# Moving adaLN weight tiles, a small S5 product and a second group of moving columns in a two-layer trunk kernel

## The chip, the cores and the metric

One Trainium2 chip, one of its cores. The metric is the device time of one execution in microseconds (us), the median of three runs; less is better.

## The reference, cut to what matters

A trunk of two residual layers over x (1 x 512 tokens x 1024), with a conditioning vector c. Both layers take six 1024-wide modulation vectors ("adaLN": shift, scale, gate for the mixer and for the FFN) from c.

```python
c_act = jax.nn.silu(c)
for i in range(DEPTH):                                   # DEPTH = 2
    mod = (c_act @ ada_w[i] + ada_b[i])[:, None, :]
    sh_m, sc_m, gt_m, sh_f, sc_f, gt_f = jnp.split(mod, 6, axis=-1)
    hn = rms_norm(h, norm_mix_w[i]) * (1.0 + sc_m) + sh_m
    h = h + gt_m * mixer(hn)          # layer 0: gated DeltaNet beside S5; layer 1: stick-breaking attention
    hn = rms_norm(h, norm_ffn_w[i]) * (1.0 + sc_f) + sh_f
    h = h + gt_f * swiglu(hn, ffn_w_in[i], ffn_w_out[i])
return rms_norm(h, final_norm_w)

# the S5 half of layer 0 (32 groups of 16 channels, 64 complex states each)
bb_re = f_re[..., None] * br - f_im[..., None] * bi
bb_im = f_re[..., None] * bi + f_im[..., None] * br
bu    = einsum('blgh,gph->lbgp', uf, bb)                 # real and imaginary
x     = scan over time of  x = a * x + bu
y     = Re(C x) + d_skip * uf
y     = gelu(y);  y = y * sigmoid(y @ glu_w + glu_b)
```

Everything is float32.

## The kernel before

Five instruction streams are written out by hand (SP issues the DMAs, PE is TensorE, ACT is ScalarE, DVE is VectorE, POOL is GpSimd), each in a fixed order, tied by semaphores. There is no planner: an instruction that waits holds back everything written after it on its engine. Large products are float32 made of three products of rounded parts (lines 478 to 480), with weights that SP loads into two `raw` slots, that ACT rounds into `whi` and whose rest DVE writes into `wlo` (`lo`, line 1632).

The order in layer 0, up to its output projection, is this.

- **Start.** x is transposed and normed. For parts 0 and 1 of the modulation (shift and scale of the mixer) DVE multiplies 16 preloaded tiles of `ada_w` by an element of `c_act` and accumulates them (`ada0_tile`, lines 1611 and 1614: tile n = 8 part + t), PE sums over partitions (`mod_parts`, line 554), then DVE and ACT write the eight normed tiles `hn_hi`, `hn_lo`, and PE begins the input projection with them. After these, and after `lo(1, 1)`, DVE waits for the S5 matrices (`bc_in`), computes `bb_re`, `bb_im` (lines 1769 to 1774), and from them the rows `wt_re`, `wt_im` (lines 1728 to 1730), then `lo(2, 0)`, which PE's next weight slot needs.
- **Parts 2 to 5** of the modulation, 32 tiles of 512 KB, come through two buffers `ada0_in`. SP issues the load of tile n only when DVE has used tile n - 2 (`sp.wait_ge(ada_used, n - 1)`). DVE runs the tiles in pairs between its other work.
- **Delta rule.** Each product of the list `GDN_STAGES` is done for four heads in turn, in a ring of four PSUM banks: a bank is filled again only when DVE or ACT has drained what was in it. `gr` is PE's line 756; DVE turns it into `dec` (line 1900), ACT exponentiates that and then drains `gr` itself, and the transposes `kt` and `vt` (line 743) wait for that drain. Then follow `lt` (drained at line 1911), `at` (line 1917), the S5 output `y`, and the products `l`, `d2`, `x1`, `d4`, `x2`, `d8t`, `x3` (lines 743 and 746; `onto`, line 1941, adds x1, x2 and x3 into X).
- **The S5 output.** PE writes y in eight rounds r of four lanes: per lane a product of `m_in` with a group's `u_rows` (line 781), then two with the states (784, 787). The second and third write into the same columns. In the rounds 0 to 6 the first is 2 x 64 columns wide, and the next round starts over (`start=True`) in the second 64. ACT drains the four banks into `u_rows` (line 1357). SP then stores `u_rows` to `y_dram` with eight DMAs (line 411), waits until all are stored, and loads it back in another layout into `y_s5` with four DMAs (line 417). ACT waits for `y_in`, applies GELU (line 1365) and copies to `ys_hi` (line 1366), and only after that, in its own order, drains `d8t` into `DbT`, which PE's `x3` reads. The GLU projection (`four_blocks(10, B_GLU, ...)`, lines 478 to 480 with `ys_hi`) stands behind `x3` on PE.

In ACT's stream the order is:

```python
            for hd in range(NH):
                drain("d4", hd, Da)
            act.wait_ge(y_in, 64)
            step(act.activation(y_s5[:, :, :, :], y_s5[:, :, :, :], ACT.Gelu_apprx_tanh))
            act.activation(ys_hi[:, :, :], y_s5[:, :, :, :].rearrange("p k j c -> p k (j c)"), ACT.Copy)\
               .then_inc(ys_hi_done, 1)
            for hd in range(NH):
                drain("d8t", hd, DbT)
```

Of the kernel before, what the change touches and what calls it, by code (L numbers as in the profile page):

```python
# [22 lines left out]
P = 128  # L23
# [52 lines left out]
def trunk(nc, x, c, ada_w, ada_b, norm_mix_w, norm_ffn_w, ffn_w_in, ffn_w_out, hy_w_in, hy_conv_w,  # L76
# [4 lines left out]
    with ctx:  # L81
# [250 lines left out]
        def _(sp):  # L332
# [16 lines left out]
            def ada0_tile(part, t):  # L349

                n = 8 * part + t
                if n >= 18:
                    sp.wait_ge(ada_used, n - 1)
                src = ada_w[0].rearrange("(p t) n -> p t n", t=8)[:, t, part * D:(part + 1) * D]
                sp.dma_start(ada0_in[n % 2][:, :], src).then_inc(ada0_ld[n % 2], 16)
# [45 lines left out]
            for s in range(2):  # L401
                load_slot(10 + s, s, cols(s5_glu_w[0], 256 * s, k=4)(s))
            for t in range(8):
                ada0_tile(4, t)
            for t in range(2):
                ada0_tile(5, t)
            for i in range(SC):
                if i == 0:
                    for q in range(4):
                        wait_drained(sp, "y", q)  # L410
                sp.dma_start(y_dram[i].rearrange("(g h) c -> h g c", h=GH),
                             u_rows[i * GH:(i + 1) * GH, :, :]).then_inc(y_out, 16)
            for t in range(2, 4):
                ada0_tile(5, t)
            sp.wait_ge(y_out, 128)
            for t in range(4):
                sp.dma_start(y_s5[:, t, :, :],
                             y_dram[:, t * P:(t + 1) * P, :].rearrange("i p c -> p i c")).then_inc(y_in, 16)
            for t in range(4, 8):
                ada0_tile(5, t)  # L420
            with sp.Fori(0, 2) as i:
# [53 lines left out]
        def _(pe):  # L475
# [296 lines left out]
            def lanes(r):  # L772
                for n, (_, b, _) in enumerate(slots):
                    i, par = 8 * (n // 2) + r, n % 2
                    yield bank[b][:, r * NC:], slice(64 * par, 64 * par + 64), i, 2 * i + par

            for r in range(8):
                wide = 2 if r < 7 else 1
                for o, rows, i, g in lanes(r):

                    pe.matmul(o[:, 0:wide * NC], m_in[:, g, :],  # L781
                              u_rows[:, g:g + wide, :].rearrange("p a c -> p (a c)"), start=True, stop=False)
                for o, rows, i, g in lanes(r):
                    pe.matmul(o[:, 1:NC], v_re[rows, i, 1:SC + 1, :], s_re[rows, i, 0:NC - 1],
                              start=False, stop=False)
                for o, rows, i, g in lanes(r):
                    last = pe.matmul(o[:, 1:NC], v_im[rows, i, 1:SC + 1, :], s_im[rows, i, 0:NC - 1],
                                     start=False, stop=True)
                    if r == 7:
                        last.then_inc(gdn_done, 1)  # L790
# [758 lines left out]
        def _(dve):  # L1549
            count = [0]  # L1550

            def step(ins):

                count[0] += 1
                ins.then_inc(dve_step, 1)
                dve.wait_ge(dve_step, count[0])
# [153 lines left out]
            last.then_inc(pw_done, 1)  # L1710
            dve.wait_ge(pw_done, 1)
            pr = pw_re[:, 0:SC, :][:, ::-1, :].rearrange("p k i -> p i k")
            pi = pw_im[:, 0:SC, :][:, ::-1, :].rearrange("p k i -> p i k")
# [49 lines left out]
            lo(1, 1)  # L1763

            dve.wait_ge(bc_in, 16 * 4)
            f_re = f_co[:, 0, :].unsqueeze(2).to_broadcast([P, PAIRS, GH])
            f_im = f_co[:, 1, :].unsqueeze(2).to_broadcast([P, PAIRS, GH])
            t0 = bb_t[:, :, :]
            step(TTO(t0, b_im[:, :, :], f_im, MUL))
            step(TTO(bb_re[:, :, :], b_re[:, :, :], f_re, MUL))  # L1770
            step(TTO(bb_re[:, :, :], bb_re[:, :, :], t0, SUB))
            step(TTO(t0, b_re[:, :, :], f_im, MUL))
            step(TTO(bb_im[:, :, :], b_im[:, :, :], f_re, MUL))
            TTO(bb_im[:, :, :], bb_im[:, :, :], t0, ADD).then_inc(bb_done, 1)
            dve.wait_ge(bb_done, 1)

# [109 lines left out]
            TS(k_minus[:, :, :], k_gain[:, :, :], -1.0, None, MUL).then_inc(k_cols, 1)  # L1886
            for t in range(2):
                ada0_tile(4, t)
# [13 lines left out]
            for hd in range(NH):  # L1902
                src, free = product("kt", hd)
                dve.tensor_copy(k_tok[:, hd, :, :], src).then_inc(free, 1)
            for t in range(2, 4):
                ada0_tile(4, t)
# [7 lines left out]
            for hd in range(NH):  # L1914
                src, free = product("at", hd)
                wait_drained(dve, "lt", hd)
                TTO(attnT[:, hd, :, :], src, dec[:, hd, :, :], MUL).then_inc(free, 1)
            for t in range(4, 6):
                ada0_tile(4, t)
# [4 lines left out]
            lo(11, 1, 1024)  # L1924
            for t in range(6, 8):
                ada0_tile(4, t)
            dve.wait_ge(scan_done, 1)
# [15 lines left out]

            for t in range(2):
                ada0_tile(5, t)
            onto("x1", X, ADD)
            for t in range(2, 4):
                ada0_tile(5, t)
            for hd in range(NH):
                src, free = product("d4t", hd)  # L1950
                dve.tensor_copy(DaT[:, hd, :, :], src).then_inc(free, 1)
            for t in range(4, 6):
                ada0_tile(5, t)
            onto("x2", X, ADD)
            for t in range(6, 8):
                ada0_tile(5, t)
            mod_parts(2, 4)
# [404 lines left out]
```

## Time and profile before

| | |
|---|---|
| time, median of 3 runs | 1417.69 us (1417.52 to 1418.36) |
| the profiled execution's own time | 1417.69 us |
| span, first to last instruction | 1416.1 us |
| PE busy, share of the span | 1357.8 us, 96% |
| DVE busy | 742.0 us, 52% |
| ACT busy | 507.5 us, 36% |
| POOL busy | 140.9 us, 10% |
| mean granted TensorE clock | 0.97 of full speed |

A busy PE is not PE at its peak, since matmuls are pipelined. Times in the rows are microseconds from the span's start. A plain float32 product has two records for each `matmul` call, a transpose has one. "SPq" rows are DMA issues by SP. The other 1.6 us of the time lie around the span.

### The profile page before, as it was taken

Reading aid. Unit: us, or ns where it says so; the run is one execution under the profiler, and the core shown is the slowest. Engines: PE = TensorE matmul, PEld = TensorE weight load, DVE = VectorE, ACT = ScalarE, POOL = GpSimd, SP = SyncE. Lnnn points to the kernel's source line nnn. Section 1 sums busy time; section 2 is a strip of 40 time slices with the busy share of each in tenths; the row PEclk is TensorE's granted clock in tenths of the full one; section 3 lists DMA queues with packets and bytes.
Section 4 is the critical chain, followed back from the end, with each engine's and each line's share of the span. In section 5 each row is a group of like instructions: output and inputs, shape, how many; then the busy total and the mean of one; then the engine's idle time right before and its main releaser. Section 6 shows DMA issues by size and latency. Waiting matters only on the chain.

```text
span 1416.1 us, 17787 instructions
## 1 busy us (share of the span) xinstructions
PE 1357.8 (96%) x6949; PEld 1147.8 (81%) x6949; DVE 742.0 (52%) x801; ACT 507.5 (36%) x586; POOL 140.9 (10%) x216
## 2 busy tenths in 40 slices
PE   6899999999989999999999999999979999999997
PEld 6688888999778888888887888887768888888886
DVE  5889858675575553336654343444473333333343
ACT  5354633333332231132223264565342322222232
POOL 4307975000000000000000000000000000000000
PEclk9899999999989999999998999999989999999999
DMA  9384644610346752436623212210233323433222
GB/s 316 128 149 140 183 122 121 177 40 22 96 143 194 241 194 68 117 105 222 212 81 108 82 58 69 82 45 23 81 92 95 89 77 88 129 93 93 81 75 78
DMA packets 201635, 163.14 MB, mean 115 GB/s; under 512 B 25517, under 2 KB 191626, under 8 KB 199530
## 3 DMA queue, kind: packets, MB, share of 16 engines
q1 hardware_dynamic: 198352, 136.24, 33.5%
q0 software_dynamic: 2720, 25.99, 5.1%
q8 instruction: 40, 0.66, 0.2%
q10 hardware_dynamic: 506, 0.12, 0.1%
q14 instruction: 17, 0.14, 0.0%
HBM read 157.21 MB, written 4.19 MB: 114 GB/s over the span
## 4 chain that ended last, share of the span: by engine, by line
PE 88%; DVE 6%; ACT 2%; issue 1%; DMA 1%; SPq 0%; DVEq 0%; ACTq 0%
PE banks L478 24%; PE banks L480 24%; PE banks L479 24%; PE banks L746 4%; PE banks L1010 1%; PE banks L554 1%; PE banks L1037 1%; PE banks L572 1%; DMA ada_first<-in_ada_w_dram 1%; DVE ada_acc L1614 1%; PE banks L527 1%; PE banks L1028 1%; PE banks L1027 1%; PE banks L781 1%; DVE wlo L1632 1%
## 5 line engine op out<-in xcount | busy, mean ns | idle before, releaser
L478 PE MATMUL banks<-hn_hi,whi 128*128 128x512 f32 x992 | 392.9, 396 | 9.5 <-DVE hn_lo L1664 5.0
L479 PE MATMUL banks<-hn_lo,whi 128*128 128x512 f32 x992 | 389.7, 393 | 0.0
L480 PE MATMUL banks<-hn_hi,wlo 128*128 128x512 f32 x992 | 389.4, 393 | 0.0
L1632 DVE TENSOR_TENSOR wlo<-raw,whi 128x2048 fp32r<-128x2048 f32 (+3 forms) x107 | 227.8, 2130 | 125.3 <-ACT whi L1205 65.4
L1211 ACT ACTIVATE whi<-raw 128x2048 fp32r<-128x2048 f32 (+1 forms) x66 | 123.1, 1865 | 314.4 <-PE banks L480 314.2
L478 PEld LDWEIGHTS banks<-hn_hi,whi 128*128 128x128 f32 x992 | 188.8, 190 | 52.3 <-issue 11.4
L480 PEld LDWEIGHTS banks<-hn_hi,wlo 128*128 128x128 f32 x992 | 188.5, 190 | 40.0
L479 PEld LDWEIGHTS banks<-hn_lo,whi 128*128 128x128 f32 x992 | 188.9, 190 | 38.6
L478 PE MATMUL banks<-ff_hi,whi 128*128 128x512 f32 x416 | 164.1, 394 | 0.0
L479 PE MATMUL banks<-ff_lo,whi 128*128 128x512 f32 x416 | 162.9, 392 | 0.0
L480 PE MATMUL banks<-ff_hi,wlo 128*128 128x512 f32 x416 | 162.8, 391 | 0.0
L2046 DVE TENSOR_TENSOR tmp<-tmp,banks 128x512 f32<-128x512 f32 x44 | 30.3, 689 | 210.4 <-PE banks L480 210.4
L2018 DVE SCALAR_TENSOR_TENSOR h<-banks,mod,h 128x512 f32<-128x512 f32 (+1 forms) x46 | 34.5, 750 | 131.2 <-PE banks L480 131.1
L480 PEld LDWEIGHTS banks<-ff_hi,wlo 128*128 128x128 f32 x416 | 78.7, 189 | 16.6
L478 PEld LDWEIGHTS banks<-ff_hi,whi 128*128 128x128 f32 x416 | 78.7, 189 | 16.3 <-DVE wlo L1632 0.3
L479 PEld LDWEIGHTS banks<-ff_lo,whi 128*128 128x128 f32 x416 | 78.7, 189 | 16.1
L1416 ACT ACTIVATE tmp<-banks 128x512 f32<-128x512 f32 x44 | 26.3, 598 | 131.5 <-PE banks L480 131.5
L1205 ACT ACTIVATE whi<-raw 128x2048 fp32r<-128x2048 f32 (+3 forms) x43 | 69.8, 1629 | 7.2 <-PE banks L480 7.2
L2054 DVE SCALAR_TENSOR_TENSOR ada_acc<-ada_in,c_act,ada_acc 128x3072 f32<-128x3072 f32 x16 | 54.6, 3413 | 0.0
L2338 POOL DMA_DIRECT2D ada_in<-in_ada_w_dram x16 | 8.5, 532 | 451.8 <-DVE ada_acc L2054 302.8
L1614 DVE SCALAR_TENSOR_TENSOR ada_acc<-ada_in,c_act,ada_acc 128x1024 f32<-128x1024 f32 x28 | 42.8, 1527 | 16.3 <-DMA ada_in<-in_ada_w_dram 15.3
L1231 ACT ACTIVATE sq<-h 128x512 f32<-128x512 f32 x24 | 15.1, 630 | 70.7 <-DVE h L2018 70.7
(435 smaller groups left out, 1745.5 us busy)
## 6 DMA issues: line engine op xcount, KB each, us to landing
raw<-in_ffn_w_in_dram SPq DMA_DIRECT2D x88, 512.0 KB, 5.0
ada_in<-in_ada_w_dram POOLq DMA_DIRECT2D x16, 1536.0 KB, 6.3
ada_in<-in_ada_w_dram SPq DMA_DIRECT2D x32, 512.0 KB, 4.6
raw<-in_ffn_w_out_dram SPq DMA_DIRECT2D x32, 384.0 KB, 3.9
raw<-in_sb_w_in_dram SPq DMA_DIRECT2D x24, 512.0 KB, 4.1
raw<-in_hy_w_in_dram SPq DMA_DIRECT2D x20, 512.0 KB, 6.1
raw<-in_ffn_w_out_dram SPq DMA_DIRECT2D x32, 320.0 KB, 3.6
ada_first<-in_ada_w_dram SPq DMA_DIRECT2D x8, 1024.0 KB, 16.0
```

Of the source, the lines that this page charges most:

```text
L478: pe.matmul(o, lh, rh, start=first, stop=False)
L479: pe.matmul(o, lh, rl, start=False, stop=False)
L480: return pe.matmul(o, ll, rh, start=False, stop=last)
L746: product(name, hd, lambda o, c_: pe.matmul(o, l[:, hd, c_, :], r[:, hd, c_, :], start=True, stop=True))
L1205: act.activation(whi[s][:, 0:width], raw[s][:, 0:width], ACT.Copy).then_inc(hi_done, 1)
L1211: act.activation(whi[s][:, 0:width], raw[s][:, 0:width], ACT.Copy).then_inc(hi_done, 1)
L1416: act.activation(tmp[0][:, :], bank[2 * s], ACT.Silu).then_inc(gate_act, 1)
L1614: STT(acc[:, :], src, c_act[:, t:t + 1], acc[:, :], MUL, ADD)\
L1632: TTO(wlo[s][:, 0:width], raw[s][:, 0:width], whi[s][:, 0:width].bitcast(F32), SUB)\
L2018: STT(h[:, m, :], bank[b], mod[:, bass.ds(gate + m, 1)], h[:, m, :], MUL, ADD)\
L2046: TTO(tmp[1][:, :], tmp[0][:, :], bank[2 * s + 1], MUL).then_inc(up_mul, 1)
L2054: STT(ada1_acc[:, :], ada1_in[s][:, :], c_act[:, bass.ds(i * 2 + (s - 2), 1)], ada1_acc[:, :], MUL, ADD).then_inc(ada_used, 1)
```

## The change

It has four edits. SP issues all of `ada0` parts 4 and 5 ahead of the stores of y. The first product of each lane in a round of y has the 64 columns of its own group alone. The block that makes `bb_re` and `bb_im` moves ahead in DVE's stream, from behind `lo(1, 1)` to behind the powers (`pw_done`), ahead of the first adaLN tiles. And the pairs of adaLN tiles of parts 4 and 5 each move one place ahead in DVE's stream: four tiles instead of two stand ahead of the wait for `gates`, and none behind the additions of x2.

```diff
@@ SP
-            for t in range(8):
-                ada0_tile(4, t)
-            for t in range(2):
-                ada0_tile(5, t)
+            for part in range(4, 6):
+                for t in range(8):
+                    ada0_tile(part, t)
             for i in range(SC):
...
                 sp.dma_start(y_dram[i].rearrange("(g h) c -> h g c", h=GH),
                              u_rows[i * GH:(i + 1) * GH, :, :]).then_inc(y_out, 16)
-            for t in range(2, 4):
-                ada0_tile(5, t)
             sp.wait_ge(y_out, 128)
             for t in range(4):
                 sp.dma_start(y_s5[:, t, :, :],
                              y_dram[:, t * P:(t + 1) * P, :].rearrange("i p c -> p i c")).then_inc(y_in, 16)
-            for t in range(4, 8):
-                ada0_tile(5, t)
@@ PE
-                    yield bank[b][:, r * NC:], slice(64 * par, 64 * par + 64), i, 2 * i + par
+                    yield bank[b][:, r * NC:(r + 1) * NC], slice(64 * par, 64 * par + 64), i, 2 * i + par
             for r in range(8):
-                wide = 2 if r < 7 else 1
                 for o, rows, i, g in lanes(r):
-                    pe.matmul(o[:, 0:wide * NC], m_in[:, g, :],
-                              u_rows[:, g:g + wide, :].rearrange("p a c -> p (a c)"), start=True, stop=False)
+                    pe.matmul(o, m_in[:, g, :], u_rows[:, g, :], start=True, stop=False)
@@ DVE
             dve.wait_ge(pw_done, 1)
+            dve.wait_ge(bc_in, 16 * 4)
+            ...  (the six products and sums of bb_re, bb_im, moved as they are)
+            dve.wait_ge(bb_done, 1)
...
             lo(1, 1)
-            dve.wait_ge(bc_in, 16 * 4)
-            ...
-            dve.wait_ge(bb_done, 1)
@@ DVE, adaLN tiles
             TS(k_minus[:, :, :], k_gain[:, :, :], -1.0, None, MUL).then_inc(k_cols, 1)
-            for t in range(2):
+            for t in range(4):
                 ada0_tile(4, t)
...  (after the copies of kt)
-            for t in range(2, 4):
+            for t in range(4, 6):
                 ada0_tile(4, t)
...  (after at)
-            for t in range(4, 6):
+            for t in range(6, 8):
                 ada0_tile(4, t)
...  (after lo(11))
-            for t in range(6, 8):
-                ada0_tile(4, t)
+            for t in range(2):
+                ada0_tile(5, t)
...  (ahead of x1)
-            for t in range(2):
+            for t in range(2, 4):
                 ada0_tile(5, t)
             onto("x1", X, ADD)
-            for t in range(2, 4):
+            for t in range(4, 6):
                 ada0_tile(5, t)
...  (after d4t)
-            for t in range(4, 6):
+            for t in range(6, 8):
                 ada0_tile(5, t)
             onto("x2", X, ADD)
-            for t in range(6, 8):
-                ada0_tile(5, t)
             mod_parts(2, 4)
```

## Rows read from the trace of the kernel before

**Rows 1.** The page: the chain that ended last, shares by engine.
```profile
PE 88%; DVE 6%; ACT 2%; issue 1%; DMA 1%; SPq 0%; DVEq 0%; ACTq 0%
```

**Rows 2.** Waits of PE, 30 to 400 us: total, times, longest.
```profile
PE banks L746 <- DVE X L1941: 2.8, 2, 1.9
```

**Rows 3.** Timeline of DVE, 35 to 66 us: start, duration, instructions, idle time before.
```profile
35.73 2.67 DVE L1614 SCALAR_TENSOR_TENSOR ada_acc<-ada_first,c_act,ada_acc 128x1024 f32<-128x1024 f32 x2 [0.42 <-DMA ada_first<-in_ada_w_dram]
39.22 0.26 DVE L1741 COPY ada_bias<-banks 128x96 f32<-128x96 f32 x1 [0.83 <-PE banks L599]
...
62.41 0.42 DVE L1769 TENSOR_TENSOR bb_t<-b_im,f_co 128x256 f32<-128x256 f32 x1
...
65.16 1.23 DVE L1728 TENSOR_TENSOR wt_t<-bb_im,pw_im 128x1024 f32<-128x1024 f32 x1
```

**Rows 4.** Timeline of PE, around 82 us.
```profile
82.51 0.50 PE L478 MATMUL banks<-hn_hi,whi 128*128 128x512 f32 x1 [0.99 <-DVE wlo L1632]
```

**Rows 5.** DMA issues of the S5 matrix that comes last: KB each, us to landing.
```profile
b_im<-in_s_b_im_dram POOLq DMA_DIRECT2D x2, 64.0 KB, 8.1
```

**Rows 6.** Timeline of DVE, 193 to 206 us.
```profile
193.81 2.25 DVE L1611 TENSOR_SCALAR ada_acc<-ada_in,c_act 128x1024 f32<-128x1024 f32 x1
196.16 2.92 DVE L1614 SCALAR_TENSOR_TENSOR ada_acc<-ada_in,c_act,ada_acc 128x1024 f32<-128x1024 f32 x1
201.90 4.23 DVE L1900 TENSOR_SCALAR dec<-banks,gc 128x128 f32<-128x128 f32 x16 [2.82 <-PE banks L756]
```

**Rows 7.** Loads of the 32 adaLN tiles, issue to landing.
```profile
DMA to landing us min/median/max: 3.5/4.6/6.2
```

**Rows 8.** Timeline of POOL, the end of its scan.
```profile
203.05 1.74 POOL L2289 TENSOR_TENSOR s_im<-s_im,scan_a 128x784 f32<-128x784 f32 x1
```

**Rows 9.** The chain that ended last, rounds 6 and 7 of y.
```profile
232.23 1.09 PE banks L781 x8
...
234.35 1.03 PE banks L781 x8
```

**Rows 10.** Timeline of TensorE's weight loads (PEld), round 7 of y.
```profile
234.28 0.97 PEld L781 LDWEIGHTS banks<-u_rows,m_in 128*128 128x128 f32 x8
```

**Rows 11.** Timeline of SP's DMA issues, 238 to 262 us.
```profile
238.39 7.30 SPq L411 DMA_DIRECT2D y_rows_dram<-u_rows  x8
...
248.30 4.72 SPq L417 DMA_DIRECT2D y_s<-y_rows_dram  x4
```

**Rows 12.** The four loads of line 417, issue to landing.
```profile
DMA to landing us min/median/max: 5.1/5.5/6.4
```

**Rows 13.** Timeline of DVE, 251 to 264 us.
```profile
251.40 2.67 DVE L1614 SCALAR_TENSOR_TENSOR ada_acc<-ada_in,c_act,ada_acc 128x1024 f32<-128x1024 f32 x2
...
260.32 1.28 DVE L1614 SCALAR_TENSOR_TENSOR ada_acc<-ada_in,c_act,ada_acc 128x1024 f32<-128x1024 f32 x1 [0.44 <-DMA ada_in<-in_ada_w_dram]
```

**Rows 14.** Timeline of ACT, 257 to 264 us.
```profile
257.05 0.60 ACT L1331 ACTIVATE Da<-banks 128x512 f32<-128x512 f32 x1 [1.19 <-PE banks L746]
...
258.96 1.91 ACT L1365 ACTIVATE y_s<-y_s 128x2048 f32<-128x2048 f32 x1
260.90 1.91 ACT L1366 ACTIVATE ys_hi<-y_s 128x2048 fp32r<-128x2048 f32 x1
263.51 0.60 ACT L1331 ACTIVATE DbT<-banks 128x512 f32<-128x512 f32 x1 [0.70 <-PE banks L746]
```

**Rows 15.** Timeline of PE, 262 to 275 us (d8t, x3, GLU).
```profile
262.35 3.81 PE L746 MATMUL banks<-DaT,Da 128*128 128x128 f32 x32 [0.87 <-DVE X L1941]
...
269.48 5.45 PE L746 MATMUL banks<-X,DbT 128*128 128x128 f32 x32
274.68 0.47 PE L478 MATMUL banks<-ys_hi,whi 128*128 128x512 f32 x1
```

**Rows 16.** Stage 41 to 44 us: busy per engine, granted clock, DMA share, GB/s.
```profile
41.00:44.00 3.00, 0.00 (x0) 0.00 (x0) 2.79 (x3) 0.70 (x2) 2.79 (x4) 0.53 0.25 80
```

**Rows 17.** The chain that ended last, around 254 us.
```profile
254.41 5.88 DMA ada_in<-in_ada_w_dram
```

More of the change, by code:

```diff
@@ L1711, in _ @@
             dve.wait_ge(pw_done, 1)
+            dve.wait_ge(bc_in, 16 * 4)
+            f_re = f_co[:, 0, :].unsqueeze(2).to_broadcast([P, PAIRS, GH])
+            f_im = f_co[:, 1, :].unsqueeze(2).to_broadcast([P, PAIRS, GH])
+            t0 = bb_t[:, :, :]
+            step(TTO(t0, b_im[:, :, :], f_im, MUL))
+            step(TTO(bb_re[:, :, :], b_re[:, :, :], f_re, MUL))
+            step(TTO(bb_re[:, :, :], bb_re[:, :, :], t0, SUB))
+            step(TTO(t0, b_re[:, :, :], f_im, MUL))
+            step(TTO(bb_im[:, :, :], b_im[:, :, :], f_re, MUL))
+            TTO(bb_im[:, :, :], bb_im[:, :, :], t0, ADD).then_inc(bb_done, 1)
+            dve.wait_ge(bb_done, 1)
             pr = pw_re[:, 0:SC, :][:, ::-1, :].rearrange("p k i -> p i k")
@@ L1763, in _ @@
             lo(1, 1)
-            dve.wait_ge(bc_in, 16 * 4)
[L1766 to L1774, printed above, removed]
-            dve.wait_ge(bb_done, 1)
             w_rows(0, 0)
```

## The prediction

> **What bounds the kernel now.** I began with the page's chain of work that ended last: nearly nine tenths of it is PE [rows 1]. So a microsecond counts only where it moves a PE product. The change lies in the first 290 us of the span, so next I read PE's waits there, then the timelines of PE, DVE, ACT, POOL and SP from 28 us to the GLU projection, and last the transfers' landing times and the granted clock. Two things are to be seen. Ahead of 200 us, behind the first projection's start, the one pause of PE that an edit reaches is 0.99 us at 82.51, for the weights that DVE splits behind the S5 rows [rows 4]. From `gr` (200 us) to the GLU (274.68) PE, DVE, ACT and SP hand work round in a ring: DVE waits 2.82 us for `gr` at 201.90 [rows 6], PE waits 2.8 us in all for DVE's sums of X [rows 2], and SP's trip of y through memory ends about where ACT asks for it: the loads are issued by 253.0 [rows 11], and ACT's GELU runs at 258.96, behind its last d4 drain and a table load, with no wait in front [rows 14].
>
> **The change part by part.** Times of the changed kernel are worked out as shifts of these rows.
>
> *The S5 block (edit 3).* Its six operations run from 62.41 to 65.16, 2.75 us [rows 3]. Ahead of the first tiles they push these back by 2.75, but DVE idles 0.42 and 0.83 us among them [rows 3]; both gaps go, and 1.50 us is left. The normed tiles, and PE's first projection, start 1.50 later. The loads of b are issued by 6 us and take 8.1 [rows 5], so the wait at 28 us is free. Behind `lo(1, 1)` DVE comes to the rows of wt 2.75 - 1.50 = 1.25 earlier than now, so PE's weights of slot 2 are no longer late: the 0.99 wait [rows 4] takes up most of the 1.50. **+0.5 us** is left; the bounds are 0 (a gap elsewhere covers it) and +1.5 (the wait stays).
>
> *Two tiles more before `gates` (edit 4).* Each of the other pairs gives its place to the next pair, so the places keep their cost; two tiles go from behind x2 to before `dec`. DVE reaches the wait now at 199.1 (196.16 + 2.92) and stands 2.82 us [rows 6]. But a tile is not there at once: the load of tile 34 is issued only when tile 32 is used, that of 35 when 33 is. With the +0.5, tile 32 is used at 196.6, and a load takes 4.6 in the median, 3.5 to 6.2 [rows 7]: tile 34 is there at 201.2. It runs beside POOL's long scan operations, which end at 204.8 + 0.5 [rows 8]; beside them a tile took 2.92 [rows 6], otherwise 1.28 [rows 13]. So tile 34 ends near 204.1. Tile 35 (33 used at 199.6, loaded at 204.2) takes 1.8, between the two, and ends at 206.0. `dec` starts at 206.0, where it would start at 202.4: **+3.6 us**. Bounds: +2.0 with loads of 3.5, +6.3 with loads of 6.2 and both tiles at 2.92.
> Behind `dec` wait ACT's exponentials, behind these ACT's drains of `gr`, and behind those PE's `kt` and `vt`, whose banks they free. So PE stands some 4 us. Where PE stood from 41 to 44 us its granted clock was at 0.53, its lower level of 1.2 GHz [rows 16]. I take **+0.5 us** for transposes of `kt` and `vt` at that level (estimate; 0 if DVE's own work covers them, 2 if none does).
>
> *Narrow products (edit 2).* The trace has both forms: rounds 0 to 6 with 128 columns, round 7 with 64. The eight records of round 6 took 1.09 us, those of round 7 took 1.03 [rows 9]. The weight loads are the reason: they take 0.97 in round 7 as in every round before it [rows 10], half the columns or not. Seven rounds at 0.06: **-0.4 us**. (If the time went with the columns, it would be 7 x 1.09 / 2 = 3.8; round 7 excludes that.)
> By the Trainium skill, "TensorE: Matmul & The Clock Gate", section Step-by-step: what each phase is for, throughput is one column a cycle; for 56 records less 64 columns each at 2.4 GHz that would be an estimated 1.5 us of gain, and the trace does not agree with it here: it shows 0.06 us a round.
>
> So from the S5 output to x1 everything stands at 0.5 + 3.6 + 0.5 - 0.4 = **+4.2 us**.
>
> *No tiles behind x2 (edit 4).* Tile 45 now waits 0.44 for its load, and PE 0.87 for X right behind it [rows 13, 15]. With the loads one place ahead the 0.44 goes: -0.4 at `d8t`. The tiles that leave the place behind x2 lie beside PE's `d8t` and sums, which do not wait for them: nothing more is gained.
>
> *The stores of y behind all tile loads (edit 1).* This is the large one. Now SP begins to store y at 238.39 [rows 11]. After the change it must first issue the load of tile 47, which waits until DVE has used tile 45, and tile 45 stands behind the additions of x1. Those end where the pair at 251.40 starts [rows 13], shifted 255.6; the pair (44, 45, both loaded long before) takes 2.6, so tile 45 is used at 258.2 and the stores begin at 258.4: 20 us later than now, 16 more than the shift explains. The trip takes as long as now: 9.9 from the first store to the first load (238.39 to 248.30), then 4.72 of issue less 0.9 for the last of the four, and 5.5 to land [rows 11, 12], so 9.3. y is there at 277.6.
> Queued behind ACT's wait for it are GELU and copy, 3.85 (258.96 to 262.81), then the drains of d8t, of which the first takes 0.60 [rows 14], and for that PE's x3 waits, and behind x3 the GLU. From x3's start to the GLU's it is 5.2 (269.48 to 274.68), for products that take 3.81 in d8t, so it runs at a low clock already [rows 15]. The GLU starts at 277.6 + 3.85 + 0.6 + 5.2 = 287.3. Now it is 274.68: **+12.6 us**, of which 4.2 - 0.4 would be there without the trip and 8.8 are the trip's. The bounds of the trip are -1.5 (fewer tile loads share the DMA engines; landings of 5.1) and +1.5 (landings of 6.4 and x3 wholly at half clock).
> By the Trainium skill, "DMA: Bandwidth & Descriptors", section Anatomy of one DMA — SWDGE (gpsimd) path, a transfer costs about 2.0 us fixed and its bytes at 436 GB/s; for 1 MiB out and 1 MiB back that would be an estimated 8.8 us for the trip. That would make this the rival "trip in time" below; the trace disagrees, with 19.2 us.
>
> Behind the GLU nothing gives time back: the remaining products hang on PE in turn, the tiles are done, and the output weights, which SP loads behind y, are wanted by PE only behind the inverse, u, w and the state products that follow the GLU. **Sum:** 1417.69 (the profiled execution's own time, equal to the median) + 12.6 = 1430.3 us.
>
> **The rivals.**
> *Trip in time.* y is back before PE has finished d8t and the sums. x3 would start at 269.48 + 3.8 = 273.3, so y must be there by 268.8, 8.8 earlier than I have it. For it: the transfers carry only 2 MiB. Against it: 19.2 us in rows 11 and 12. Then +3.8, 1421.5 us.
> *The chain is the price list.* This one ends faster. The chain that ended last goes through 5.88 us of a tile load before tile 45 [rows 17], the tile's 1.28, and the pair at 251.40, 2.67, and nowhere through y. If those 9.8 us really set the end and ACT does not wait for y, the order with earlier loads wins 9.8 and the sum is 9.8 - 4.6 (the first three terms) + 0.4 = 5.6 faster, 1412.1 us. It decides if PE now stands during the load; but PE shows 0.87 of idle time there [rows 15], so at most that can be won, and y must come by 268.8 too.
> *Late loads and a long low clock.* Tiles 34 and 35 at their upper bound (+2.7 on my term), and `kt`, `vt` at the lower clock throughout (+1.5): +16.8, 1434.5 us. For it: POOL's long operations stand beside both tiles [rows 8]. Against it: the median load.
> *The edits do nothing.* Each wait would have to be covered: 1417.7.
>
> **How the numbers follow.** Forecast (y late, 1426 to 1433.5) 0.80; late loads 0.07; trip in time 0.06; faster chain 0.03; nothing 0.04. The lower bounds alone give 12.6 - 0.5 - 1.6 - 0.5 - 1.5 = 8.5, 1426.2; the upper bounds together 12.6 + 1 + 2.7 + 1.5 + 1.5 = 19.3, which I do not expect at once. The range is 1425.5 to 1434.5. A measurement of this kernel tells 0.2%, 2.8 us, from no change. Faster by over 0.2%: 0.03. Within: 0.05. Slower: 0.92 (the trip in time, +3.8, counts here).
>
> **What would show it.** In the changed profile: no wait of PE for `wlo` near 83 us and the first projection 1.5 later; two `ada_acc` tiles between 200 and 206, `dec` at about 206, PE idle about 4 us ahead of `kt`; eight records of line 781 at 1.03; SP's line 411 at about 258; ACT idle some 16 us before GELU, ending near 278; PE idle 8 to 9 us before x3; the GLU near 287; all later stages as long as now. It would be wrong if DVE or ACT reach tile 45 or GELU earlier than in my sum, or if stages behind the GLU change.

## The result and the profile after

The changed kernel takes 1443.58 us in the median of four runs (1442.03 to 1444.15), beside 1418.03 us (1417.52 to 1420.73) for the kernel before in as many. The ratio is 1.0175, 95% interval 1.0157 to 1.0193: 25.5 us slower. I had predicted slower, 1430.3 us with a range to 1434.5. The sign was right, the size was half of it. The profiled execution took 1442.45 us with a span of 1440.8, 24.7 more than before; its mean granted clock was 0.956 of full speed.

All of it arises ahead of the GLU projection. Each column below is a start in us from a timeline; "forecast" is the start that the prediction's own shifts give.

| | before | forecast | after |
|---|---|---|---|
| `gr`, PE | 200.70 | 201.2 | 199.57 |
| `dec`, DVE | 201.90 | 206.0 | 207.14 |
| first round of y, PE | 219.43 | 224.0 | 224.67 |
| `l`, PE | 236.97 | 241.2 | 253.80 |
| first store of y, SP | 238.39 | 258.4 | 272.00 |
| first load of y, SP | 248.30 | 268.3 | 282.10 |
| GELU, ACT | 258.96 | 277.6 | 288.85 |
| x3, PE | 269.48 | 282.1 | 293.33 |
| GLU, PE | 274.68 | 287.3 | 299.24 |

The row to look at is `l`. Up to the first round of y the kernel is 5.2 us late, 0.6 more than forecast. Between the first round and `l` it loses 11.6 us more (29.13 instead of 17.54), where I had it gain 0.4.

First the timeline of PE of the changed kernel; its rows answer to [rows 4], [rows 9] and [rows 15].

```profile
209.46 5.83 PE L738 MATMUL banks<-ident,conv 128*128 128x128 f32 x32 [6.15 <-ACT qdT L1323]
...
224.67 1.08 PE L774 MATMUL banks<-u_rows,m_in 128*128 128x64 f32 x8 [1.32 <-DVE dec L1909]
...
226.78 1.97 PE L774 MATMUL banks<-u_rows,m_in 128*128 128x64 f32 x8
...
253.80 3.64 PE L738 MATMUL banks<-ident,LT 128*128 128x128 f32 x16 [0.34 <-ACT u_rows L1349]
...
279.36 3.81 PE L741 MATMUL banks<-DaT,Da 128*128 128x128 f32 x32 [0.48 <-DVE X L1933]
283.00 3.63 PE L549 MATMUL banks<-ones,ada_acc 128*128 128x1 f32 x32
293.33 6.16 PE L741 MATMUL banks<-X,DbT 128*128 128x128 f32 x32 [6.69 <-ACT DbT L1323]
299.24 0.48 PE L473 MATMUL banks<-ys_hi,whi 128*128 128x512 f32 x1
```

The first round's narrow products take 1.08 us for eight records, much as forecast. From the second round on the same eight records take 1.97. `l`, 2.10 us before, takes 3.64 in its turn. The stages say why. The columns are: stage, its length, busy time and records of PE, of the weight loads, of DVE, ACT and POOL, then the granted clock, the DMA share and GB/s. After:

```profile
224.60:226.70 2.10, 2.03 (x24) 1.96 (x24) 2.00 (x2) 0.00 (x0) 2.10 (x2) 0.97 0.00 0
226.70:240.00 13.30, 13.30 (x82) 12.47 (x80) 13.20 (x9) 0.00 (x0) 12.38 (x8) 0.50 0.27 80
240.00:253.00 13.00, 13.00 (x87) 12.21 (x88) 1.74 (x2) 0.00 (x0) 3.21 (x3) 0.50 0.28 81
253.00:257.00 4.00, 3.65 (x21) 3.50 (x20) 2.01 (x4) 2.06 (x4) 0.00 (x0) 0.50 0.00 0
257.00:260.00 3.00, 3.00 (x28) 3.00 (x27) 2.93 (x5) 1.20 (x2) 0.00 (x0) 0.95 0.03 5
```

And the y rounds of the kernel before, all eight of them:

```profile
219.40:236.90 17.50, 16.99 (x192) 15.51 (x192) 17.24 (x11) 0.67 (x2) 16.58 (x10) 1.00 0.29 77
```

So the granted clock is 1.00 (2.4 GHz) through the rounds before, and 0.50 (1.2 GHz) through rounds 2 to 8 after. PE is busy in both, without a gap: in 26 us behind the first round it never waited. The clock was back at 0.95 as soon as the products of the delta rule (line 741) followed. A round takes 3.80 us now (the chain's steps of 1.90, 1.05 and 0.85, shown below) and took 2.12.

The chain that ended last, of the changed kernel (start, us, what). It now goes through every round of y and then through y's trip; in the chain before, [rows 17], a tile's load stood there:

```profile
226.85 1.90 PE banks L774 x8
228.75 1.05 PE banks L776 x8
229.80 0.85 PE banks L779 x8
...
278.52 3.56 DMA y_rows_dram<-u_rows
283.15 0.86 SPq L414
284.05 4.78 DMA y_s<-y_rows_dram
288.85 1.92 ACT y_s L1357
```

Next PE's waits from 30 to 430 us after (total, times, longest); they answer to [rows 4]. The wait of 0.99 for `wlo` near 82 us is gone, as forecast; the 0.2 that is left is a later one, which the kernel before has too (1.2 us in two waits there). 6.2 and 6.7 us are new.

```profile
PE banks L741 <- ACT DbT L1323: 6.7, 1, 6.7
PE banks L738 <- ACT qdT L1323: 6.2, 1, 6.2
...
PE banks L473 <- DVE wlo L1624: 0.2, 1, 0.2
```

SP's DMA issues after, answering to [rows 11]: the stores stand behind sixteen tile loads.

```profile
187.02 84.80 SPq L355 DMA_DIRECT2D ada_in<-in_ada_w_dram  x16
272.00 7.38 SPq L410 DMA_DIRECT2D y_rows_dram<-u_rows  x8
282.10 2.82 SPq L414 DMA_DIRECT2D y_s<-y_rows_dram  x4
```

DVE's timeline after, ahead of `dec`, answering to [rows 6]: the two added tiles and their short waits.

```profile
201.92 2.52 DVE L1606 SCALAR_TENSOR_TENSOR ada_acc<-ada_in,c_act,ada_acc 128x1024 f32<-128x1024 f32 x1 [0.47 <-DMA ada_in<-in_ada_w_dram]
204.93 2.29 DVE L1606 SCALAR_TENSOR_TENSOR ada_acc<-ada_in,c_act,ada_acc 128x1024 f32<-128x1024 f32 x1 [0.49 <-DMA ada_in<-in_ada_w_dram]
207.14 4.22 DVE L1892 TENSOR_SCALAR dec<-banks,gc 128x128 f32<-128x128 f32 x16
```

### The profile page after: what moved, and what is told of

Read it like the earlier page. It is cut to its first block, busy times and chain, and to the rows that moved or that the text cites. A ratio compares the mean times of both kernels' runs of the same rounds, so it can differ in the third digit from the quotient of the medians.

```text
span 1440.8 us, 17788 instructions
## 1 busy us (share of the span) xinstructions
PE 1371.0 (95%) x6949; PEld 1161.3 (81%) x6949; DVE 744.7 (52%) x801; ACT 507.2 (35%) x586; POOL 143.1 (10%) x216
## 4 chain that ended last, share of the span: by engine, by line
PE 88%; DVE 6%; ACT 3%; issue 2%; DMA 2%; SPq 1%; ACTq 0%; DVEq 0%
PE banks L473 24%; PE banks L475 24%; PE banks L474 24%; PE banks L741 4%; DVE ada_acc L1606 1%; PE banks L1002 1%; PE banks L1029 1%; PE banks L774 1%; PE banks L549 1%; PE banks L738 1%; DMA c_col<-in_c_dram 1%; PE banks L522 1%; PE banks L1020 1%; PE banks L1019 1%; PE banks L776 1%
```

## The experiments

Each version ran beside the kernel before on the same chip. The medians of the kernel before were 1417.88 us (15 runs), 1418.21 (23), 1417.32 (23) and 1418.33 (17) in the four groups below; single runs of it lie between 1408.9 and 1431.3. A start read from one profile belongs to that one execution; the costs below go by the medians.

### Are the narrow products themselves the cause?

**Edit 2 alone**, in the kernel before. Theory A is that the narrow products let the clock fall; theory B looks for the cause in what the other edits put ahead of the rounds.

```diff
-                wide = 2 if r < 7 else 1
-                    pe.matmul(o[:, 0:wide * NC], m_in[:, g, :],
-                              u_rows[:, g:g + wide, :].rearrange("p a c -> p (a c)"), start=True, stop=False)
+                    pe.matmul(o, m_in[:, g, :], u_rows[:, g, :], start=True, stop=False)
```

> The kernel before with edit 2 alone: the first product of each lane of y moves 64 columns. Theory A (the narrower products let the granted clock fall in the y rounds, as in the changed kernel from 226.7 us on): the rounds and the products l after them run at the lower clock, the y rounds take some 27 us instead of 17, and the kernel is 11 to 14 us slower. Theory B (the fall comes from what the other edits do ahead of the rounds, PE's 6 us stand ahead of kt and the shifted work around it; the narrow form is worth what the row of round 7 says): clock 1.0 in the rounds, the kernel 0.4 us faster, same within 0.2%.

Measured: 1428.20 us (1423.80 to 1433.58, 10 runs), ratio 1.0078 (1.0057 to 1.0100), +10.3 us. The timeline of PE and the stage of rounds 2 to 8:

```profile
220.28 1.08 PE L779 MATMUL banks<-u_rows,m_in 128*128 128x64 f32 x8 [1.32 <-DVE dec L1914]
...
225.41 1.97 PE L779 MATMUL banks<-u_rows,m_in 128*128 128x64 f32 x8
```

```profile
222.30:248.60 26.30, 25.98 (x170) 24.26 (x169) 15.47 (x10) 0.72 (x2) 16.13 (x10) 0.52 0.28 80
```

This profiled execution took 1432.4 us, one of the longer ones of the ten. The clock falls behind the second round's first product, with no late tile and no pause of 6 us ahead. A holds, B falls. The 10.3 us are a little under the 11 to 14 expected.

**The changed kernel with edit 2 undone** (edits 1, 3 and 4; the diff above, backwards).

> The changed kernel with edit 2 undone (the first product moves 128 columns again; edits 1, 3 and 4 stay). Theory A: the clock stays at 1.0 in the y rounds, all later work including the stores of y stands 12 to 13 us earlier, and the kernel is 12 to 13 us slower than before (the size of my forecast). Theory B: the clock falls as in the changed kernel and the kernel stays about 25 us slower.

Measured: 1431.25 us (1430.79 to 1444.03, 4 runs), ratio 1.0133 (1.0072 to 1.0193), +13.4 us. Its rounds are at full clock, and its GLU starts at 288.20, where the prediction had 287.3:

```profile
225.70:243.20 17.50, 17.00 (x192) 15.51 (x192) 16.94 (x11) 0.63 (x2) 16.58 (x10) 1.00 0.31 90
```

That is the sum I had made without its term for edit 2, 12.6 + 0.4 = 13.0. Edit 2's +10.3 and these +13.4 are 23.7 of the 25.5 us.

### What the other edits cost one at a time

**Edit 1 alone**: SP issues all tile loads ahead of the stores of y.

```diff
-            for t in range(2):
-                ada0_tile(5, t)
+            for t in range(8):
+                ada0_tile(5, t)
             for i in range(SC):
...
-            for t in range(2, 4):
-                ada0_tile(5, t)
             sp.wait_ge(y_out, 128)
...
-            for t in range(4, 8):
-                ada0_tile(5, t)
```

> The kernel before with edit 1 alone: SP issues all tile loads ahead of the stores of y. Theory 'the trip of y is paid beyond its slack': DVE uses tile 45 behind d4t, at about 261, the stores start at 261.5 instead of 238.4, the trip takes 16.9 us (as measured in the changed kernel) to 19, y is there at 278 to 281, and the GLU starts at 289 to 291 instead of 274.7: 14 to 16 us slower. Rival 'trip in time' (the stores' place costs nothing by itself): within 3 us of before.

Measured: 1430.73 us (1429.16 to 1443.93, 4 runs), ratio 1.0131 (1.0070 to 1.0192), +12.9 us, against 14 to 16 expected. SP's issues and PE's x3:

```profile
258.89 7.22 SPq L410 DMA_DIRECT2D y_rows_dram<-u_rows  x8
268.51 3.00 SPq L414 DMA_DIRECT2D y_s<-y_rows_dram  x4
```

```profile
279.83 6.33 PE L741 MATMUL banks<-X,DbT 128*128 128x128 f32 x32 [13.40 <-ACT DbT L1326]
285.92 0.48 PE L473 MATMUL banks<-ys_hi,whi 128*128 128x512 f32 x1
```

Nothing hides the trip of y: PE stands 13.4 us for a drain that ACT does behind GELU. The rival "trip in time" falls. The GLU is 11.2 us later than before, less than the wait of 13.4, in part because in this profile the stage from 194 to 200 us ran at clock 1.00, where before it ran at 0.65. (Its y rounds, with the wide first product, held the clock. Right behind them it fell: `l` took 3.35 us in place of 2.10, at 0.50 from 234 us on.)

**The same edit on top of the other three**: the changed kernel with edit 1 undone.

> The changed kernel with edit 1 undone (edits 2, 3 and 4 stay). The stores of y start when y is drained, at about 255 us in place of 272. The exposed part of the trip, PE's 6.7 us ahead of x3, goes; the loads of tiles 42 and 43 are then issued behind the stores and hold x1 by some 4 us. Theory 'the trip is exposed by its place': 3 to 7 us faster than the changed kernel, 18 to 22 slower than before. Rival (the place of the stores costs nothing in a kernel whose y rounds end this late): as the changed kernel, 25 slower.

Measured: 1435.87 us (1431.92 to 1445.01, 4 runs), ratio 1.0131 (1.0082 to 1.0180); by the medians +17.7. So edit 1 costs 25.5 - 17.7 = 7.8 us in company and 12.9 alone. The waits of PE in this version (30 to 430 us) and its timeline:

```profile
PE banks L746 <- DVE X L1938: 6.2, 3, 3.7
```

```profile
286.24 3.81 PE L746 MATMUL banks<-DaT,Da 128*128 128x128 f32 x32 [0.48 <-DVE X L1938]
293.38 3.82 PE L746 MATMUL banks<-X,DbT 128*128 128x128 f32 x32
296.95 0.47 PE L478 MATMUL banks<-ys_hi,whi 128*128 128x512 f32 x1
```

y is in time here, and yet x3 starts at 293.38, as in the changed kernel (293.33): `d8t` starts 6.9 us later than there (286.24 and 279.36), behind DVE's wait for a tile. Edit 1 takes away that wait and puts the trip of y in its place. What it still costs in these two profiles is x3 at a low clock behind the pause, 2.3 us at the GLU (299.24 and 296.95); the other 4.1 of the 6.4 us between the two spans lie behind the GLU, where this execution kept a higher clock (1137.4 us from the GLU to the end, and 1141.4 and 1141.6 in the profiles of before and after). With four runs that lie 13 us apart, I take 2 to 8 us as edit 1's price in company.

**Edit 4 alone** shows the wait for the tile in its pure form. DVE's tiles each go one place ahead, and SP's order stays.

```diff
-            for t in range(2):
+            for t in range(4):
                 ada0_tile(4, t)
...  (each later pair one place ahead, none behind x2)
```

> The kernel before with edit 4 alone: each pair of tiles one place earlier in DVE's stream. My theory: dec starts 3 to 5 us later than at 201.9, PE stands 4 to 6 us ahead of kt; with SP's order of before the loads of tiles 42 and 43 are issued behind the stores of y, so x1 is held 2 to 4 us as well. In all 5 to 10 us slower. Rival (the two tiles more fit into the 2.8 us that DVE stood there, the later gap is closed): within 2 us of before.

Measured: 1427.69 us (1425.79 to 1428.72, 6 runs), ratio 1.0063 (1.0023 to 1.0103); by the medians +9.8. Its timeline of DVE:

```profile
205.59 4.21 DVE L1901 TENSOR_SCALAR dec<-banks,gc 128x128 f32<-128x128 f32 x16
...
255.69 2.68 DVE L1614 SCALAR_TENSOR_TENSOR ada_acc<-ada_in,c_act,ada_acc 128x1024 f32<-128x1024 f32 x2 [8.57 <-DMA ada_in<-in_ada_w_dram]
```

`dec` starts 3.7 us later (the term was 3.6). The 8.57 us are new: DVE asks for tiles whose loads SP issues only behind the stores of y. So edits 1 and 4 cost about 13 and 10 us alone and, with edit 3, 13.4 together: each removes part of the other's wait.

**Edit 3 alone**: the S5 block ahead of the first tiles.

> The kernel before with edit 3 alone: the S5 block ahead of the first adaLN tiles. My step: the normed tiles 1.5 us later, PE's wait for the weights of slot 2 (0.99 us) gone, 0.5 us left: same within 0.2%. Rival (PE's longer pause ahead of the first projection also moves its low clock, as the changed kernel's longer stretch at 0.5 up to 59 us hints): 1.5 to 3 us slower by the time PE reaches gr.

Measured: 1420.88 us (1417.07 to 1432.80, 12 runs), ratio 1.0021 (0.9988 to 1.0053). The +2.7 by the medians lie within the interval, so by the times my +0.5 is neither shown nor refuted. The profiles speak for more: here `gr` starts at 202.76, 2.1 us later than before, which lies in the rival's 1.5 to 3. PE's waits from 30 to 210 us show where a cost would sit: the wait for the tiles' sum grows by 2.8 us, and the one of 1.0 for `wlo` is gone. This version:

```profile
PE banks L554 <- DVE ada_acc L1614: 7.0, 1, 7.0
```

The kernel before:

```profile
PE banks L554 <- DVE ada_acc L1614: 4.2, 1, 4.2
...
PE banks L478 <- DVE wlo L1632: 1.0, 1, 1.0
```

### Which property of the narrow rounds lowers the clock?

**One-column sums made wide.** The trace of before has another stretch of products with few columns: the modulation sums (line 554), 32 products of one column each. Its stages, PE busy throughout:

```profile
188.00:192.00 4.00, 4.00 (x33) 3.92 (x32) 1.80 (x1) 0.00 (x0) 3.92 (x3) 0.92 0.79 255
192.00:194.00 2.00, 2.00 (x7) 1.71 (x8) 1.24 (x7) 0.06 (x1) 1.92 (x2) 0.50 0.42 160
```

The fall does not come every time. The changed kernel has the same one-column sums, at 190.46, and its clock stayed at 1.00 behind them:

```profile
194.00:200.00 6.00, 6.00 (x30) 5.02 (x30) 5.61 (x8) 1.50 (x2) 5.84 (x4) 1.00 0.27 79
```

If few columns lower the clock, more columns in these sums should keep it. The surplus columns are written over by the next sum, and the last sum has one column.

```diff
+                        wide = n_wide if (part + n, k) != (part + len(accs) - 1, KT - 1) else 1
-                        last = pe.matmul(bank[b][:, m:m + 1], acc[:, k * P:(k + 1) * P], ones[:, 0:1],
+                        last = pe.matmul(bank[b][:, m:m + wide], acc[:, k * P:(k + 1) * P], ones[:, 0:wide],
                                          start=True, stop=True)
...  (n_wide=64 for parts 2 and 3, n_wide=128 for parts 4 and 5)
```

> The kernel before with the sums of the modulation parts 2 to 5 (one moving column each, line 554) widened to 64 columns for parts 2 and 3 and 128 for parts 4 and 5; the surplus columns are overwritten by the next sum. Behind these sums the clock of before is at 0.5 from 190.5 to 198 us and from 269.6 to 273 us. Theory A (few moving columns let the clock fall): with wide sums it stays at 1.0 behind at least one of them, the stretch behind it is 1.5 to 3 us shorter, the kernel 1.5 to 4 us faster. Rival (the sums are 3.6 us long and the fall is due to the work around them): the same stretches at 0.5, same time.

> The kernel with wide sums once more, since its interval (0.9945 to 1.0006) just touches no change. Theory: the median is again 3 to 5 us below the kernel before. Rival: the gain was the spread of runs, median within 1 us of before.

Measured: 1413.49 us (1410.64 to 1428.29, 12 runs), ratio 0.9975 (0.9945 to 1.0006); and in the second group 1414.12 (1409.82 to 1424.38, 12 runs), ratio 0.9969 (0.9943 to 0.9996). That is 4 to 5 us less than the kernel before, twice, the second time with an interval just below 1; it is the only version here that beats both kernels. Its stages in the second group, and behind them the kernel before's from 264 on:

```profile
190.00:200.00 10.00, 10.00 (x66) 9.01 (x66) 8.06 (x13) 1.52 (x3) 9.77 (x5) 1.00 0.39 115
264.00:280.00 16.00, 15.61 (x98) 13.84 (x98) 7.48 (x10) 3.21 (x4) 0.00 (x0) 1.00 0.30 100
```

```profile
264.00:280.00 16.00, 16.00 (x107) 15.09 (x106) 8.20 (x9) 3.87 (x6) 0.00 (x0) 0.89 0.48 157
```

x3, which takes 5.45 us in [rows 15], takes 3.82 here, and the GLU starts at 270.77, 3.9 us earlier. (This execution, 1409.82 us, is the shortest of its twelve, as it also kept a higher clock in several stretches behind the GLU; in the first group's profile, 1414.21 us, the GLU starts at 270.91.) One profile against one proves little here, since the level varies, so take all that there are. Behind the first sums, near 190 us, the clock fell in six of the ten profiles with one-column sums and in none of the four with wide ones. Behind the second sums, leaving out the three profiles in which PE stood there anyway, it fell in six of seven with one-column sums, and in none of the four with wide ones. The sums take no longer with 64 or 128 columns than with one: their weight loads set their time.

**Narrow rounds behind wide sums**, to see whether the earlier low stretch has a hand in the y rounds (`wide = 1` in the version above).

> The kernel with wide sums and with the narrow first product of y (edit 2). Theory A: the two are independent: the clock stays at 1.0 behind the first sums and falls in the y rounds; 6 to 15 us slower than with wide sums alone, 3 to 10 slower than before. Rival (the fall in the y rounds hangs on the earlier low stretch at 190 to 198 us): with the sums wide the y rounds keep clock 1.0 in the narrow form too, and the kernel is as fast as with wide sums alone.

Measured: 1424.36 us (1423.47 to 1427.31, 10 runs), ratio 1.0049 (1.0021 to 1.0077): +10.9 over the median 1413.49 of the wide sums with wide rounds (another group, its own kernel before within 0.9 us). The rounds:

```profile
218.20:245.20 27.00, 26.69 (x170) 24.96 (x168) 15.42 (x10) 0.70 (x2) 16.07 (x10) 0.50 0.24 78
```

The clock is 0.50 again, so the low stretch near 190 us isn't needed for it. With that, four versions have a narrow first product and no other (the changed kernel, edit 2 alone, edits 2 to 4, and this one), and in all four profiles the clock falls to 0.50 by the end of the second round and stays there. All seven profiles with the 128-column product are at 1.00 through the rounds.

**The same columns with twice the weight loads.** Each lane computes its two groups of 64 columns by two products, each of which loads `m_in` anew.

```diff
-                    pe.matmul(o[:, 0:wide * NC], m_in[:, g, :],
-                              u_rows[:, g:g + wide, :].rearrange("p a c -> p (a c)"), start=True, stop=False)
+                    for a in ((1, 0) if r < 7 else (0,)):
+                        pe.matmul(o[:, a * NC:(a + 1) * NC], m_in[:, g, :], u_rows[:, g + a, :],
+                                  start=True, stop=a == 1)
```

> The kernel before with the 2 x 64 columns of each lane moved by two products of 64 columns (the surplus one first, its result overwritten) instead of one of 128. The columns moved in a round are those of before, the weight loads of line 781 double. Theory A1 (what holds the clock is how much PE moves per record or per time, and a 64-column product leaves it waiting for its weights): the clock falls in the rounds as with edit 2 alone; with 16 records of line 781 a round instead of 8 the rounds take up to 5.7 us each at the low clock; 20 us or more slower. Rival A3 (it is the sum of columns in a round, however cut): clock 1.0, each of seven rounds 0.9 us longer, 6 us slower.

> The kernel with two 64-column products in place of one of 128, looked at once more: its profiled run held the clock in the y rounds (1422.8 us), four other runs took 1442 to 1444. If this look falls on a run of 1442 to 1444, the y rounds are at clock 0.5 in it, over 5 us each; if the extra 20 us of those runs lie elsewhere, the rounds are as in the first look.

Measured: 1443.15 us in the median of five runs, ratio 1.0175 (1.0131 to 1.0218). Four of them took 1441.97 to 1443.61 us, and the profiled one 1422.8. One more run took 1442.56. The two profiled runs show the same program at the two levels. The one of 1422.8 us:

```profile
220.00:225.00 5.00, 5.00 (x55) 4.80 (x56) 5.00 (x5) 0.00 (x0) 4.24 (x3) 1.00 0.54 186
```

The one of 1442.56 us, its stage and its timeline of PE:

```profile
228.00:240.00 12.00, 12.00 (x72) 11.41 (x73) 8.24 (x5) 0.00 (x0) 9.65 (x6) 0.50 0.30 89
```

```profile
223.06 3.67 PE L780 MATMUL banks<-u_rows,m_in 128*128 128x64 f32 x16
228.57 3.67 PE L780 MATMUL banks<-u_rows,m_in 128*128 128x64 f32 x16
```

A round takes 5.5 us (223.06 to 228.57) at the lower level and 2.97 at the higher. From the first round to `l` it is 41.57 us (218.75 to 260.32) and 23.42 (216.68 to 240.10): 18.2 of the 19.8 us between the two executions. The other four runs were not profiled; that their rounds stood at the lower level too is read from their times alone, which lie within 1.2 us of 1442.56. So as many columns as before, thinned out by weight loads, lose the clock in most executions, and the number of columns in a round doesn't decide by itself. How many columns come with each weight load would fit all forms tried; so would how many pass in a microsecond. These runs don't tell the two apart.

**More columns for each weight load**: products of up to 256 columns, four groups, of which three are written over later.

```diff
-                wide = 2 if r < 7 else 1
+                wide = min(4, 8 - r)
```

> The kernel with wide sums, and the first product of y moving up to 4 x 64 = 256 columns. If the wide form of before is only just enough to hold the clock, and the runs of before at 1430 us (clock 0.955) are ones in which it fell in the y rounds, such runs vanish here; the records of line 781 get longer (256 columns), which I put at 0 to 3 us in all. Rival: the high runs have another place and stay as frequent (4 of 23 in the kernel before).

Measured, with the wide sums: 1417.24 us (1413.51 to 1421.44, 12 runs), ratio 0.9995 (0.9969 to 1.0020). The timeline of PE:

```profile
224.57 1.99 PE L782 MATMUL banks<-u_rows,m_in 128*128 128x256 f32 x8
```

Eight records of 256 columns take 1.99 us, those of 128 take 1.16, of 64 take 1.10, all at full clock. Past 128 columns the columns set the time, and the extra 0.83 us in each of five rounds (and 0.4 in one of 192 columns) take back what the wide sums won. So 128 columns, as the kernel before has them, were the best width tried: nearly free, since the weight loads set the time anyway, and enough to keep the clock in all seven profiles.

## Why the prediction was wrong

**Edit 2, "-0.4 us": this is the step that failed.** It measured +10.3 us alone. I asked which of columns and weight loads sets the time at a given clock, and that answer stands: the first round, still at clock 0.97, took 1.08 us. But I took the row of round 7 [rows 9] as the price of a narrow round, and round 7 ran at clock 1.0 behind seven wide ones. Eight narrow rounds in a row are another thing: in all four profiles that have them the clock is down to 0.50 by the end of the second. The prediction never asked what the y rounds' clock would be. It could have: it said itself that x3 "runs at a low clock already", and the stage from 192 to 194 us at 0.50 stands right behind 32 one-column products with PE busy throughout. That stage would have shown that a fall was possible, not that it was certain. In both places PE falls to 1.2 GHz without ever standing idle. I had linked a low clock to a standing PE [rows 16] and looked no further.

By the Trainium skill, "TensorE: Matmul & The Clock Gate", section LDWEIGHTS (loading the stationary operand), a load's time hangs on its columns and not on its rows; for 128 columns that is an estimated 107 ns. The trace agrees on the rows: a load of 64 rows lasts 187 ns there, one of 128 rows 192. Both last longer than 107, and they overlap, so that eight of 128 rows take 0.97 us [rows 10], 0.121 us each. At clock 0.50 the changed kernel's eight take 1.78 us, 0.22 each. So the weight loads, which hide the columns, slow down with the clock too, and that is why a lower clock costs nearly the whole factor.

**The S5 block, +0.5.** The first projection started 2.03 us later (53.53 instead of 51.50), not 1.50, and the wait for `wlo` went as forecast (though it is absent as well in the profiles of edit 1 alone and edit 2 alone, so this edit need not be what removed it). `gr` nevertheless started 1.1 us earlier than before, since in this profile the stage from 194 to 200 us ran at clock 1.00 instead of 0.65. That is luck. Set beside profiles at the same clock in this stage, the edit costs 1.0 to 2.7 us at `gr`: 199.57 and 198.97 with it (the changed kernel, and edits 1, 3 and 4) against 196.87 (edit 1 alone) at the higher; 202.76 and 202.54 (edit 3 alone, and edits 2 to 4) against 200.70 to 201.55 (before, edits 2 and 4 alone) at the lower. So the term was too small. By the medians alone the edit's effect is within the uncertainty.

**Two tiles ahead of `dec`, +3.6 and +0.5.** Mechanism and places are as described: two tiles at 201.92 and 204.93, PE idle 6.15 us (forecast some 4), `kt` and `vt` in 5.83 us. `dec` came 5.2 later than before, 4.1 forecast, and two errors stand behind the small difference. DVE had used tile 32 only at 198.43, not at 196.6, as the sums that it waits for came 1.5 us later and one small operation (line 1877) took 0.85 longer. The two loads in turn were quicker than the 4.6 I used: tile 34 was there 3.5 us after that, and tile 35 took 3.43. The +0.5 for `kt` and `vt` did not show: from `dec` to the first round of y it is 17.53 us in both kernels. The bounds (+6.3) held it.

**The trip of y.** Stores behind tile 45, as forecast: 3.2 us behind the start of its pair, 2.8 forecast. The trip took 16.85 us (272.00 to 288.85), not 19.2: the wait for the stores was as long (10.1), but the loads were issued in 2.82 us instead of 4.72 and landed in 4.3 instead of 5.5 in the median. I had copied these from a stretch in which tile loads stood around them. The versions that keep SP's old order issue the four loads in 4.22 to 5.97 us, those with the new one in 2.79 to 3.00. PE's wait came to 6.7 us where I had 8.8, and edit 1 on top of the others to 2 to 8.

**x3 at low clock.** 5.91 us from x3 to the GLU, 5.2 forecast. Nothing behind the GLU changed: it starts 24.6 us later, and the span is 24.7 longer.

Together: 12.0 us too little for the rounds (11.6 instead of -0.4), 0.6 for the start of the rounds, 0.6 for `l`, 0.4 for the stores, 0.7 for x3, less 2.35 for the trip, make, but for rounding, the 11.9 us between 287.3 and 299.24. Without the rounds' 12.0 the forecast would have been met, as the changed kernel with edit 2 undone shows (13.4 us, forecast 13.0). That it came so close is partly luck: the S5 block cost more than forecast, the transposes and the trip less.

**Of the rivals**, "trip in time" and "the chain is the price list" fall by PE's waits for `DbT` (6.7 us; 13.4 in edit 1 alone). "Late loads and a long low clock" had the right word and the wrong place: it put the low clock at `kt` and `vt` for 1.5 us, while it held for some 30 us, from the second round of y to the end of `l`. None of the cases had the mechanism that decided.

**What stays open.** What amount of work the chip wants to keep the clock isn't told by these runs, only the order among the forms tried. The version of two narrow products held the clock in one execution of six, as far as their times tell, and the kernel before has runs of 1428.6 to 1431.3 us now and then (4 of 23 in the third group) that none of the twelve runs with 256 columns has. Twelve runs could miss them by chance, and that these are executions in which its y rounds fell to the lower level is only argued, as no profile caught one. For the width put into the second product of a lane (line 784) in place of the first there is no time, so whether it matters which product is wide is open. Nor is it shown why the stage from 194 to 200 us, and several behind the GLU, keep their clock in some executions and not in others.

## What to carry to other kernels

Before a product is made narrower, or "superfluous" columns are taken out, read the granted clock of the whole stretch and ask which products keep it up: here columns that hide behind the weight loads cost next to nothing, and taking them out cost 10 us in a stretch of 17. Do so in more than one profile, as the level over a stretch can differ from one execution to the next. A row's duration is a price only at the clock it ran at and behind what it ran behind; one narrow round among wide ones says nothing of eight in a row. And where products of one column feed a sum, widening them behind the same weight loads is a cheap thing to try; it was worth some 4 us here, which is 0.3% and just clear of the spread of runs.

## What the runs showed of the hardware that I had not expected

- TensorE goes to 1.2 GHz in the middle of a stretch in which it never waits: clock 0.50 with 13.30 us busy of 13.30 and weight loads in 12.47 of them. A busy PE is not enough to hold 2.4 GHz.
- The same program can stand at either level over the same stretch: two narrow products for each lane gave 1422.8 us at clock 1.00 in one execution, 1442.56 us at 0.50 in another.
- Levels differ between executions in other places too. From the GLU to the end it was 1141.4 and 1141.6 us in the profiles of before and after, and 1137.4 in two others (edits 2 to 4, and the second with wide sums), whose clock was higher in several stretches, the first of them behind a short pause of PE some 22 us in (1.00 in place of 0.83 over ten microseconds). Nothing that the edits touch runs there, so 4 us between two single runs need not be an edit's doing.
- Up to 128 moving columns are nearly free beside a weight load (1.10 us for eight records of 64 columns, 1.16 of 128, 1.99 of 256; 32 sums of one column 3.63 us, of 128 columns as much).
